# The samples' attention and the RWKV operands in one program

### What is the reference?

```python
def mla_attend(q_lat, q_pe, q_pos, c_kv, k_pe, k_pos, w_uv):      # for each sample: 2048 paged keys + 8 new ones
    s = (einsum('bthc,bsc->bhts', q_lat, c_kv) + einsum('bthr,bsr->bhts', q_pe, k_pe)) * MLA_SCALE
    p = softmax(where(k_pos <= q_pos, s, -inf))
    return einsum('bthc,chv->bthv', einsum('bhts,bsc->bthc', p, c_kv), w_uv)

prev = concatenate([shift0[:, None, :], rw[:, :-1]], axis=1)      # token shift
xs = rw + (prev - rw) * p['mu']
r, k, v, xw, xa, xg = split(xs, RWKV_SPLITS, axis=-1)
w_log = -softplus(-(p['w0'] + tanh(xw) @ p['w2'])) - 0.5          # low-rank products
a = sigmoid(p['a0'] + xa @ p['a2'])
g = sigmoid(xg) @ p['g2']
kk = k * p['k_k'];  kk = kk / maximum(sqrt(sum(kk * kk, -1)), 1e-12)
k = k * (1 + (a - 1) * p['k_a'])
```

### What does the change do?

The samples' and the RWKV operands' programs become one Block without a barrier between them. The shift rows, low-rank weights and states are loaded from within the samples' loop. The shift rows are turned between the two halves of the values of sample 6, tanh follows, four low-rank products stand between the halves of the values of the last sample, four more and the key sums behind them, ahead of the last output. The projection's semaphores are released ahead of the prompt's attention; the buffer `dif` is replaced by one for `rx`. The turns of page quads ahead of a maximum become 6, 4 and then 1, instead of 2.

```diff
+    def release(sems):
+        nc.clear_and_free_semaphores(sems)
+        for x in sems:
+            layer_sems.remove(x)
...
+                        release(proj_sems)
...
+                samples_seam = ExitStack()
...
-            next_part()
+                    block = samples_seam.enter_context(nc.Block())
...  # SyncE, behind the page loads
+                        sp.wait_ge(s_full, NB - 1)
+                        sp.dma_start(shrow[:, :], A["state_rwkv_shift"][0]).then_inc(sh_in, 16)
+                        sp.dma_start(lora[0:64, :], A["rwkv_w2"][0]).then_inc(lo_in, 16)
...
+                        sp.wait_ge(v_full, NB - 2)
+                        for b in range(NB):
+                            sp.dma_start(srow[:, b, :]..., A["state_rwkv"][0, b]...).then_inc(s_in, 16)
...  # TensorE
+                            if b == NB - 1:
+                                turn_shift()
                             turn_new(b)
...
                         turn_out(NB - 2)
                         values(NB - 1, 0)
+                        for n in range(4):
+                            low_rank(n)
                         values(NB - 1, 1)
                         new_values(NB - 1)
+                        for n in range(4, 8):
+                            low_rank(n)
+                        t.wait_ge(sq_ready, 1)
+                        for i, (lo, r) in enumerate(TILES):
+                            for c in range(4):
+                                mm = t.matmul(ps[4][0:r, RH * i + 2 * c:RH * i + 2 * c + 2], t2[:, c, lo:lo + r], ...)
+                        mm.then_inc(kk_full, 1)
                         turn_out(NB - 1)
...  # VectorE, sample b
-                                turns(b + 2, (0, 1))
+                            ahead = (NT, 4, 1)[min(b, 2)]
+                            turns(b + 2, range(ahead))
                             if b + 1 < NB:
                                 maximum(b + 1)
+                            turns(b + 2, range(ahead, 2))
...
+                            if b == NB - 1:
+                                v.wait_ge(sh_full, 1)
+                                dv(v, v.tensor_tensor(shT[:, :, :], ps[0][:, 0:RT * NB]..., V("rwkv_mu", 0, RT)..., ALU.mult))
+                                v.tensor_tensor(rwT[:, :, SEQ:TOK:DS], rwT[:, :, SEQ:TOK:DS], shT[:, :, :], ALU.add).then_inc(mixed, 1)
+                                v.wait_ge(lr_full, 1)
+                                v.tensor_copy(lastr[:, :], ps[1][0:(1 + NB) * RT, 0:P]).then_inc(lr_ready, 1)
...  # ScalarE
                         out_cols(NB - 2)
+                        for n in range(4):
+                            log_decay(n)
                         out_row(NB - 1)
+                        for n in range(4, 8):
+                            log_decay(n)
                         out_cols(NB - 1)
...  # VectorE, RWKV operands, behind the scans of the decay
+                            v.wait_ge(ov_full, 1)
+                            v.tensor_copy(mixT[:, 0:4, SEQ:TOK], VAL[:, 256:512]...).then_inc(ov_taken, 1)
...  # TensorE, turned values
                             for i, (lo, r) in enumerate(TILES):
+                                if i == 2:
+                                    t.wait_ge(ov_taken, 1)
```

More of the change, by code:

```diff
@@ L457, in model @@
                          "split", "full", "taken", "sq2_ready", "sum2_full", "root2_ready"))
+                    proj_sems = [ident_in, *x_in, *landed, turned, x_act, x_dve, vec_full, vec_ready, x_hi, x_split, sq_ready, sum_full, rt_ready, hi_ready, split,
+                                 full, taken, sq2_ready, sum2_full, rt2_ready]
                     at_rw = QR + LAT
@@ L1193, in model @@
                 with ExitStack() as st:
+                    srow = sbuf(st, "srow", [RD, NB, RDIM])
+                    lastr = sbuf(st, "last_rows", [(1 + NB) * RT, P])
+                    rn = sbuf(st, "kk_norm", [P, 3, RH])
+                    bks = sbuf(st, "sample_bk", [P, 2, 4, NB * DS])
                     shrow = sbuf(st, "shrow", [NB, RPROJ])
                     shT = sbuf(st, "shT", [P, RT, NB])
-                    srow = sbuf(st, "srow", [RD, NB, RDIM])
                     lora = sbuf(st, "lora", [P, RDIM])
                     g2 = sbuf(st, "g2", [P, RDIM])
-                    lastr = sbuf(st, "last_rows", [(1 + NB) * RT, P])
-                    dif = sbuf(st, "dif", [P, RT, TOK])
+                    rx = sbuf(st, "rx", [P, 3, RH, RD])
                     tw = sbuf(st, "tw", [64, TOK])
@@ L1230, in model, with _ @@
                     ROWS = [rowB[:, 0, :], rowB[:, 1, :], rowK[:, 0, :], rowK[:, 1, :], rowB[:, 2, :]]
-                    with nc.Block() as block:
+                    ov_taken = sem("ov_taken")
+                    block = samples_seam.enter_context(nc.Block())
+                    @block.sync
+                    def _(sp):
+                        load_pages(sp, 3, page_rows(3, (2, 3)))
+                        for b in range(4, NB):
+                            rows = page_rows(b, (0, 2, 1))
+                            sp.wait_ge(v_half, b - 3)
+                            load_pages(sp, b, {q: rows[q] for q in (0, 2)})
+                            sp.wait_ge(v_full, b - 3)
+                            load_pages(sp, b, {1: rows[1]})
+                        sp.wait_ge(s_full, NB - 1)
+                        sp.dma_start(shrow[:, :], A["state_rwkv_shift"][0]).then_inc(sh_in, 16)
+                        sp.dma_start(lora[0:64, :], A["rwkv_w2"][0]).then_inc(lo_in, 16)
+                        sp.dma_start(lora[64:128, :], A["rwkv_a2"][0]).then_inc(lo_in, 16)
+                        sp.dma_start(g2[:, :], A["rwkv_g2"][0]).then_inc(lo_in, 16)
+                        sp.wait_ge(v_full, NB - 2)
+                        for b in range(NB):
+                            sp.dma_start(srow[:, b, :].rearrange("v (h k) -> v h k", h=RH), A["state_rwkv"][0, b].rearrange("h v k -> v h k")).then_inc(s_in, 16)
@@ new lines, in _ @@
+                    @block.gpsimd
+                    def _(g):
+                        g.memset(pad[:, 0, :], 0.0).then_inc(zeroed, 1)
+                        for b in range(NB):
+                            if b + 1 < NB:
+                                if b:
+                                    g.wait_ge(new_full, b)
+                                g.memset(pad[:, (b + 1) % 2, :], 0.0).then_inc(zeroed, 1)
+                            if b + 2 < NB:
+                                g.wait_ge(s_full, b + 1)
+                                load_queries(g, b + 2, q_in_pool[b % 2])
+                            if 4 <= b + 3 < NB:
+                                rows = page_rows(b + 3, (3,), mybir.EngineType.Pool)
+                                g.wait_ge(v_full, b)
+                                load_pages(g, b + 3, rows, page_in_pool[(b + 3) % 4])
@@ new lines, in _, with scores, turn_probs, other_max @@
+                    @block.tensor
+                    def _(t):
+                        def scores(b):
+                            t.wait_ge(q_in[b] if b < 2 else q_in_pool[b % 2], 64 * max(b // 2, 1))
+                            if b >= 2:
+                                t.wait_ge(pg_turned, NT * (b - 1))
+                            t.wait_ge(ex_ready, b)
+                            for c in range(CB):
+                                for half in range(2):
+                                    few = slice(HALF * half, HALF * half + HALF)
+                                    for k in range(4):
+                                        rows = slice(32 * k, 32 * k + 32)
+                                        keys = pgT[rows, b % 2, few, 32 * c:32 * c + 32] if c < CB - 1 else pgR[rows, b % 2, few, :]
+                                        t.matmul(ps[k][64 * half:64 * half + 64, 0:256].rearrange("p (i r) -> p i r", i=HALF), qrep[rows, b % 2, c, :], keys,
+                                                 start=(c == 0), stop=(c == CB - 1), tile_position=(32 * k, 64 * half))
+                            new = slice(SEQ + b * DS, SEQ + (b + 1) * DS)
+                            for c in range(3):
+                                mm = t.matmul(ps[0][0:64, 256:256 + DS], qsl[c][:, b, :] if c < 2 else qrep[0:ROPE, b % 2, CB - 1, :],
+                                              latT[:, c, new] if c < 2 else kroT[0:ROPE, new], start=(c == 0), stop=(c == 2))
+                            mm.then_inc(s_full, 1)
+                        def turn_probs(b):
+                            t.wait_ge(ex_ready, b + 1)
+                            t.wait_ge(pt_taken, 2 * b)
+                            for i in range(HALF):
+                                mm = t.transpose(ps[4 + i // 4][:, (i % 4) * P:(i % 4 + 1) * P], Prow[:, i * P:(i + 1) * P], C("ident"))
+                                if i % 4 == 3:
+                                    mm.then_inc(pt_full, 1)
+                        def other_max(b):
```

(142 more changed lines are left out.)

272 lines of the change are left out of this document (52 added, 220 removed).

### Where does the old version spend its time?

One profiled execution on the slowest core, in us unless ns is written; L12 is line 12 of the kernel. 1 busy time (PEld: TensorE's weight loads), 2 busy tenths in 40 slices (PEclk: granted clock), 3 DMA queues, 4 the chain that ended last, 5 costly groups with the idle time before them and its releaser, 6 DMA issues.

```text
span 1797.6 us, 43044 instructions
## 1 busy us (share of the span) xinstructions
PE 1696.1 (94%) x19692; PEld 1127.5 (63%) x19692; DVE 641.1 (36%) x1169; ACT 333.2 (19%) x542; POOL 97.9 (5%) x149
## 2 busy tenths in 40 slices
PE   6998897798999999999999999999999999999994
PEld 6966665797999999987635335353443534467342
DVE  5537544756755545655621120100201002010121
ACT  3222224104433334425200000000000000000001
POOL 0026220000000000000000000000000000010100
PEclk9999997889999999999899999999999999999997
DMA  9244442006554445336699999999999999997995
GB/s 285 67 138 114 128 120 39 2 3 191 165 152 153 130 129 165 95 125 193 264 408 416 417 415 417 414 418 415 416 417 407 417 410 410 417 396 310 416 405 217
DMA packets 173690, 477.04 MB, mean 265 GB/s; under 512 B 31290, under 2 KB 115804, under 8 KB 142612
## 3 DMA queue, kind: packets, MB, share of 16 engines
q1 hardware_dynamic: 169038, 459.87, 67.8%
q0 software_dynamic: 4272, 14.36, 2.5%
q10 hardware_dynamic: 198, 0.05, 0.0%
HBM read 461.54 MB, written 15.83 MB: 266 GB/s over the span
## 4 chain that ended last, share of the span: by engine, by line
PE 50%; DMA 2%; SPq 1%; DVE 1%; issue 0%; ACT 0%; POOL 0%; POOLq 0%; ACTq 0%; DVEq 0%
PE bank L2666 46%; DMA ring<-in_moe_w_gu 1%; SPq L2325 1%; PE bank L321 1%; PE bank L322 1%; PE bank L323 1%; SPq L2435 1%; PE bank L2517 0%; PE bank L2640 0%; DMA ring<-y_rows_dram,y_index 0%; PE bank L2603 0%; PE bank L2532 0%; PE bank L2596 0%; PE bank L2536 0%; PE bank L2551 0%
## 5 line engine op out<-in xcount | busy, mean ns | idle before, releaser
L2666 PE MATMUL bank<-ring,x 128*32 128x512 f32 (+1 forms) x6144 | 588.1, 540 | 2.5 <-DMA ring<-in_moe_w_gu 2.2
L2666 PEld LDWEIGHTS bank<-ring,x 128*32 128x32 f32 x6144 | 214.3, 110 | 344.8 <-issue 333.8
L2666 PE MATMUL bank<-ring,hid 128*32 128x256 f32 x5376 | 292.6, 379 | 0.0
L2666 PEld LDWEIGHTS bank<-ring,hid 128*32 128x32 f32 x5376 | 177.5, 110 | 114.9 <-issue 2.3
L321 PE MATMUL bank<-x_hi,w_hi 128*128 128x320 f32 (+1 forms) x488 | 152.5, 313 | 0.0
L323 PE MATMUL bank<-x_hi,w_lo 128*128 128x320 f32 (+1 forms) x488 | 151.4, 310 | 0.0
L322 PE MATMUL bank<-x_lo,w_hi 128*128 128x320 f32 (+1 forms) x488 | 151.4, 310 | 0.0
L2134 DVE TENSOR_TENSOR w_lo<-ring,w_hi 128x2048 fp32r<-128x2048 f32 (+2 forms) x51 | 112.5, 2209 | 96.8 <-ACT w_hi L2056 96.6
L3019 DVE TENSOR_TENSOR hrow<-sil,bank 128x512 f32<-128x512 f32 (+1 forms) x48 | 26.9, 617 | 301.9 <-PE bank L2666 301.9
L2056 ACT ACTIVATE w_hi<-ring 128x2048 fp32r<-128x2048 f32 (+2 forms) x51 | 94.2, 1849 | 128.2 <-PE bank L323 125.7
L2791 ACT ACTIVATE sil<-bank 128x512 f32<-128x512 f32 (+1 forms) x48 | 22.6, 545 | 454.1 <-PE bank L2666 454.1
(11 more groups left out here) (581 smaller groups left out, 2134.1 us busy)
## 6 DMA issues: line engine op xcount, KB each, us to landing
ring<-in_moe_w_gu SPq DMA_DIRECT2D x128, 1024.0 KB
ring<-in_moe_w_down SPq DMA_DIRECT2D x112, 1024.0 KB
ring<-in_moe_w_gu SPq DMA_DIRECT2D x128, 768.0 KB
ring<-in_ffn_w_gu_even SPq DMA_DIRECT2D x44, 512.0 KB, 4.9
ring<-in_w_in_odd SPq DMA_DIRECT2D x12, 1024.0 KB, 5.4
ring<-in_ffn_w_down_even SPq DMA_DIRECT2D x10, 1024.0 KB, 5.7
proj_ring<-in_w_in_even SPq DMA_DIRECT2D x9, 1024.0 KB
pages<-in_cache_mla SPq DMA_DIRECT2D x56, 144.0 KB, 2.6
```

The costliest lines, as they stand in the source:

```text
L2666: mm = t.matmul(ps[banks[g3]][SL * y:SL * y + SL, 0:w], act[:, g3, k, :], m_ring[:, slot, at + y * w:at + (y + 1) * w], start=start, stop= ...
```

### How fast was the old version?

| | |
|---|---|
| Time, median of 3 runs (lowest to highest) | 1798.34 us (1798.04 to 1806.93) |
| Profiled execution, its span | 1799.27 us, 1797.6 us |
| PE, DVE, ACT busy share of the span | 94%, 36%, 19% |
| Granted TensorE clock, 250 to 280 us | 1.00 of full speed |
| Granted TensorE clock, 280 to 290, 290 to 300, 300 to 310 us | 0.53, 0.67, 0.60 |
| PE busy, 280 to 290 us | 2.09 us of 10 |
| DVE busy, 290 to 300, 300 to 310, 310 to 320 us | 1.19, 9.18, 9.69 us of 10 |
| DMA share, 210 to 220, 240 to 250, 250 to 260 us | 0.84, 0.69, 0.01 |

### What was predicted before the run?

Around the change the kernel waits rather than works, and VectorE is the bound after the key normalisation. The terms summed as 10 + 2.5 = 12.5 us, giving 1786 us, range 1780 to 1792.

### Faster or slower?

Faster: a run takes 0.78% less time than it did.

The changed kernel took 1787.51 us (median of 4 runs, 1785.63 to 1789.79), the kernel before 1802.63 us (median of 4 runs, 1798.04 to 1812.73). The ratio is 0.9922, with a 95% interval of 0.9895 to 0.9949: about 14 us less. The profiled executions span 1785.6 and 1797.6 us, 12.0 us apart.

The account below looks back on a forecast made before the run.

Parts of the forecast that it names:

- the kernel waits around the seam: From the samples' last copy (279.95 us) to the key normalisation (308.94 us): waits on DMA and VectorE, VectorE waiting 8.98 us.
- the key sums: End of the samples' attention: key sums at about 286 us instead of 298.8, with loads started while samples still run.
- low-rank products: TensorE's end of attention: four products move it later by about 2.4 us, with four more behind them.
- the inserted turns: Shift turns put among the last values: they move TensorE's end of attention later by 1.66 + 0.47 us.
- the key normalisation: After the key sums: moves by 9 to 11 us, not 12.6, as two things give some back.
- The values' last turn: End of attention: this turn now waits for the samples' copy on VectorE, giving back some of the gain.
- dropping the barrier: Between the two programs: named as part of the change alongside early loads, with no size of its own.
- products between the last values: Low-rank products fitted between the last values; the strongest other side: they delay attention as much as they save, 1800 us.
- earlier maxima bring 2 to 3 us in the loop: Samples' loop: three maxima waited behind page turns; one quad ahead instead of two gives 2 to 3 us in all.
- the pages' loads: Samples' loop: they still pace it, limiting the maxima's gain; on the other side, maxima only wait for pages, losing 2 us.
- the gain carries to the end: Later stages: a chain of TensorE and weight loads that starts with the key normalisation, so the full 12.5 us carries.

### Why was the prediction right, and where it missed?

The main cause of the measured 14 us is that the RWKV loads, the turns of the shift rows and tanh are done while the samples' loop still runs. With them put behind the samples' output, in one program without the barrier, the kernel took 1801.08 us (0.9990 of the time of before), with them in the loop and the low-rank products still behind that output it took 1787.21 us (0.9917). The difference has two parts, by the traces of these two kernels. From the end of the last output product (281.12 us) to the first low-rank product (289.22 us) TensorE waited for the loads, VectorE and its own turns, 8.10 us, which the kernel with early loads doesn't have; and after such waits the products and key sums ran at half clock, 12.44 us against 7.60 us when extra products kept TensorE busy. The turns put into the loop take about 1.2 us back. The sum, 8.10 + 4.84 - 1.2 = 11.7 us, is the 11.77 us by which the key sums differ between the two.

How much of it is the clock differs between executions, as three traces with late loads show. In the kernel before the wait was longer, 10.50 us (279.48 to 289.98), but the products and key sums took 8.79 us, as the clock came back sooner (0.91 and 0.94 from 294 to 298 us, in windows of 2 us), and with the new order of turns alone they took 11.35 us. So the waits are the larger part, and the clock adds 1.2 to 4.8 us over the 7.60. Of the wait of 8.10 us, the last 2.7 us come after tanh was done (286.54 us): the low-rank products then waited for VectorE's copy of the last rows, which stands behind the keys' squares there and ahead of them in the changed kernel. No run moved that copy alone, so its share of the gain stays open.

- Held: the kernel waits around the seam (the place where the two programs meet), and the key sums would come at about 286 us instead of 298.8. They came at 285.81 us. The low-rank products, set at about 2.4 us for four, took 2.42 us at full clock; the inserted turns, set at 1.66 + 0.47 us from rows at a lowered clock, took about 1.2 us.
- Roughly held: the key normalisation would move by only 9 to 11 us (of 12.8 us at the key sums, which the prediction wrote as 12.6). It moved by 11.70 us (308.94 to 297.24). The values' last turn lost only 0.36 us to the samples' copy, and the gate's products took 2.32 us instead of 4.13, as the clock was higher.
- Not needed: dropping the barrier, which the prediction named without a price. It brought the first RWKV product forward by 2.39 us, but the kernel with this and the new order of turns, and all RWKV work behind the samples' output, was as long as before (0.9990, interval 0.9965 to 1.0015). In its profiled execution the clock then stayed at 0.50 until 310 us, and the low-rank products and key sums took 12.44 us instead of 8.79.
- Not needed: products between the last values. With all of them behind the samples' output the time was the same (0.9917 against 0.9922), and the pair products came 0.58 us later after the eighth maximum.
- Missed in the profiled execution: earlier maxima bring 2 to 3 us in the loop. It took 84.54 us instead of 82.13. The fourth maximum did come 4.47 us sooner, but the scores of samples 4 and 6 (counted from 0) then ran at half clock, 6.65 and 5.40 us instead of 3.71. The prediction looked for the limit in the pages' loads, which still held a page turn for 2.30 us there, and priced no fall of the clock inside the loop. Over more runs the size may hold, though none shows it clear of noise: the order alone gave 0.9984 (2.9 us, interval 0.9968 to 1.0001), the merged program with the old order 0.9955 against 0.9922 with overlapping intervals, and of the loops in which none of the scores from sample 3 on ran at half clock, the one with the new order was 1.6 us shorter (80.54 against 82.13).
- Held: the gain carries to the end. It is 11.72 us at the first RWKV pair products and 12.0 us at the end of the span.

So the total came out near 1786 us partly by luck: the seam gave 12.3 us in the traces where 10 were summed, and the 2.5 us of the loop were lost in the profiled execution. The subtraction also began at 1798.34 us; with one more run the kernel before has a median of 1802.63 us, and the ratio, 0.9922, is a somewhat larger gain (14 us) than the 12.5 us that were summed.

A rule on the clock bears on this. The Trainium skill, on the page "TensorE: Matmul & The Clock Gate", section "Part 1: The HAM clock gate (the "warmup" mystery)", says that TensorE's clock is halved by default and that activity releases it, and that the number of slow matmuls differs between runs of one kernel. The traces agree in the main: at the seam the granted clock was 0.50 (1.2 GHz) behind the waits and 1.00 (2.4 GHz) where extra products filled them, and the same loop program had two more scores at half clock in one execution than in another. They differ in one place: with only the barrier gone the clock stayed at 0.50 from 290 to 310 us, though TensorE was busy for all of it by the records.

Another bears on tanh. The Trainium skill, on the page "ScalarE: Activation LUTs", section "Table sets: the hidden batching unit", says that exp and tanh are in one table set, so that going from one to the other needs no load. The trace agrees: tanh at 270.73 us, behind the samples' last exponential at 267.61 us, has no table load ahead of it, and the sigmoids behind it have one of 1.28 us at 277.00 us, beside the last values.

### What carries over to other kernels?

Price a seam between two programs by what the next one must wait for before its first real product (loads, small turns, a table function), and move those into the end of the stage before; in this kernel the barrier itself and the place of the products mattered little. Count the clock with it: behind a wait the products and key sums took up to 1.6 times their time (12.44 us instead of 7.60), so a wait that is gone pays again in what follows. Filling it with extra work does not, if the fill is longer than the wait: fills of 5.02 and 6.64 us in waits of 2.54 and 3.49 us left the time at 1.0004 of before. An earlier step in a loop is worth only what is left once TensorE has waited at the next one, and the clock may fall behind that wait: here a maximum 4.47 us sooner was followed by one 0.96 us later.

### What was unexpected in the hardware?

- Nearly equal gaps did and did not lower the clock. Before, TensorE was idle for 1.07 and 1.15 us around the totals ahead of the scores of sample 6, and the scores took 3.71 us; after, 1.08 and 1.15 us ahead of those of sample 4 were followed by 6.65 us. In another execution of that loop program, with the products behind attention, TensorE was idle for 0.57 and 1.15 us there and the scores took 3.71 us; the loop took 80.54 us in that one and 84.54 us in the other. What decides it isn't shown by these runs.
- The fallen clock can outlast its cause: in the kernel with only the barrier gone it stayed at 0.50 through 290 to 310 us, while TensorE was busy for all of it by the records; before, it was 0.67 and 0.60 there.
- The loop with extra products on TensorE had a new wait of 2.33 us behind the scores of sample 4 that no semaphore record explains; it stays open.
